# Ranks by comparison in the router, two residual tiles kept, zeros scattered behind the first gather, and four weight units outside the ring

## What was changed

- The router compares each value of a group of four with the other three and adds the results, which gives its place (ties go to the lower index). A place of 1 marks the group; places 1 and 2 within it mark the experts. The difference of the two logits comes from the masks.
- The tables are summed straight out of PSUM into integers; one more product adds the -1 to them. The row numbers to read, those to write, and the round count are announced one by one, in that order.
- Residual tiles 2 and 3 stay in the buffers the norm left them in, and are not read again. The scaling of all four follows the first rows' high part on ScalarE.
- The zeros come from the second gather's buffer, are scattered after gather 0, and gathers 1 and 2 wait until they have landed.
- Units 16 to 19 of each layer's 96 (gate and up of expert 3) land in four other buffers, three of them (layer 1) or all (layer 0) before the router. The ring skips them.
- The first six steps are written out on the sync, scalar and vector queues (before: two), and two fillers of TensorE are shorter.

```diff
+            for j in range(EPG):      # moe_dve, in place of the first_max steps
+                mark(tensor_tensor(beats[:, :, j, 0:j + 1], v[:, :, 0:j + 1], v[:, :, j:j + 1]..., ALU.is_ge))
+                if j < EPG - 1:
+                    mark(tensor_tensor(beats[:, :, j, j + 1:EPG], v[:, :, j + 1:EPG], v[:, :, j:j + 1]..., ALU.is_gt))
+            mark(nc.vector.tensor_reduce(rk.unsqueeze(3), beats, X, ALU.add))
+            mark(nc.vector.tensor_scalar(rt_ohg[:, w, :], rt_rk[:, w, 0:NG], 1.0, None, ALU.is_equal))
+            nc.vector.scalar_tensor_tensor(out=of_group(rt_Mb[:, w, :]), in0=place, scalar=2.5, in1=group,
+                                           op0=ALU.is_lt, op1=ALU.mult).then_inc(chosen, 1)
...
-                mark(nc.vector.tensor_copy(rt_rank[:, 0:NT + 1, :], ps_rank[:, 0:NT + 1, :]))
...
-                    own(nc.vector.tensor_copy(tab, ps_tab))
-                    own(nc.vector.tensor_tensor(tab[:, :, 1:2], tab[:, :, 0:1], tab[:, :, 1:2], ALU.add))
-                    own(nc.vector.tensor_scalar(idx[:, 0, :].unsqueeze(2), tab[:, :, 1:2], -1.0, None, ALU.add))
+                        for k in range(2):
+                            nc.vector.tensor_reduce(idx[:, k, :].unsqueeze(2), ps_tab[:, :, 0:2 + k], X, ALU.add
+                                                    ).then_inc(idx_ready[l], 1)
...
-                for n in range(TILES):
+                for n in range(2):
                     load_z(n)
...
                 gather(0)
+                pool.wait_ge(idx_ready[l], 2)
+                pool.indirect_dma_start(y_d[l], ... idx[:, 1, NE - 1:NE] ..., xg[:, 1, :], ...).then_inc(last_zero, 16)
+                nc.gpsimd.iota(token_no, ...).then_inc(pool_set, 1)
+                pool.wait_ge(last_zero, 16 * (l + 1))
                 gather(1)
                 gather(2)
...
+        aside_at = [... for v in (ysb[:, 1, :], wide[:, D:2 * D], beside, wide[:, 0:D])]
...
+                    if b == 1:        # load_moe, on the sync queue
+                        if l == 0:
+                            sp.wait_ge(o_full, NS)
+                        else:
+                            sp.wait_ge(go_full, GM)
+                            sp.wait_ge(ktok_done, GM + 1)
+                            sp.wait_ge(gated, TILES)
+                        for i in range(ASIDE - l):
+                            load_aside(l, i)
+                    if b == 3 and l:
+                        sp.wait_ge(rt_full, len(order) + TILES)
+                        load_aside(l, ASIDE - 1)
...
+                    act.wait_ge(aside_landed, 16 * ASIDE * (l + 1))   # hi_ahead, units 16 to 19
...
-                keep_busy(50)
+                keep_busy(50 if j < len(order) - 1 else 20)
...
-                keep_busy((30, 50)[t - TILES + 2])
+                keep_busy((30, 20)[t - TILES + 2])
```

More of the change, by code:

```diff
@@ L58 @@
 UNIT = 1024
+ASIDE = 4
+ASIDE_AT = 16
 U_Q = 0
@@ L108, in build_trunk @@
         slot_id = sb("slot_id", [P, P], BF16)
-        rev4 = sb("rev4", [P, EPG], F32)
+        minus = sb("minus", [1, NE, 3], BF16)
+        row_of = sb("row_of", [P, 1], F32)
         wgt = sb("wgt", [P, TILES + 1, 2], F32)
@@ L171, in build_trunk @@
         wide = weights_at[:, 2 * D:4 * D]
-        zeros = wide[:, 0:D]
         at_y = ((xg[:, 0, :], xg[:, 1, :]), (arena[:, 2 * D:3 * D], beside), (ysb[:, 0, :], ysb[:, 1, :]),
@@ L175, in build_trunk @@
         tables_at = 10 * D + KF * P
+        aside_at = [v.rearrange("p (k c) -> p k c", k=4) for v in (ysb[:, 1, :], wide[:, D:2 * D], beside, wide[:, 0:D])]
         diag = arena[:, tables_at:tables_at + D].rearrange("p (b k n) -> p b k n", b=TILES, k=2)
-        at_z = (zrow[:, 0, :], zrow[:, 1, :], ov_dn[0], ov_dn[1], arena[:, tables_at:tables_at + D])
+        at_z = [(ov_dn[0], ov_dn[1], zrow[:, 1 - l, :], zrow[:, l, :], arena[:, tables_at:tables_at + D])
+                for l in range(2)]
         take = carve()
@@ L229, in build_trunk, with aside, raw_no, raw_slot @@
         rstd_ready = sem("rstd_ready")
+        def aside(u):
+            r = u - (U_MOE0 if u < U_GV else U_MOE1) - ASIDE_AT
+            return r if 0 <= r < ASIDE else None
+        def raw_no(u):
+            return u - ASIDE * sum(u >= m + ASIDE_AT + ASIDE for m in (U_MOE0, U_MOE1))
+        def raw_slot(u):
+            return raw_no(u) % RING
+        def raw_count(u):
+            return 16 * (raw_no(u) // RING + 1)
+        def raw_free(u):
+            r = u - (U_MOE0 if u < U_GV else U_MOE1) - ASIDE_AT - ASIDE
+            return u - RING + 1 - (ASIDE if 0 <= r < RING else 0)
         def unit_src(u):
@@ L473, in all_stored, with moe_steps @@
             eng.wait_ge(last_zero, 16 * (l + 1))
[L475 to L479, removed]
+        def moe_steps(eng, step, own=2):
+            for b in range(own):
+                step(b)
+            with eng.Fori(0, (NE - 2 - own) // 4) as it:
                 turn[0] = it
-                for b in range(2, 6):
+                for b in range(own, own + 4):
                     step(b)
@@ L485, in moe_steps, with z_rows @@
             step(NE - 1)
-        def z_rows(n):
-            return at_z[n]
+        def z_rows(l, n):
+            return at_z[l][n]
         def y_rows(n, k):
@@ L552, in load_unit, with gu_src, load_aside @@
                 sp.dma_start(dst, src).then_inc(raw_landed[s], 16)
+            def gu_src(l, e, j):
+                w = (moe_w_gate, moe_w_up)[j % 2]
+                src = w[l].rearrange("e d f -> (e d) f")[bass.ds(e * D, D), :].rearrange("(p k) c -> p k c", k=KD)
+                return src[:, 4 * (j // 2):4 * (j // 2) + 4, :]
             def load_gu(l, s, e, j, ready):
                 sp.wait_ge(lo_done, ready)
[L557 to L560, removed]
+                sp.dma_start(w_raw[:, s, :].rearrange("p (k c) -> p k c", k=4), gu_src(l, e, j)
+                             ).then_inc(raw_landed[s], 16)
+            def load_aside(l, i):
+                sp.dma_start(aside_at[i], gu_src(l, 3, i)).then_inc(aside_landed, 16)
             def load_dn(l, s, e, f, ready):
@@ L571, in load @@
                 def load(kind, b, j, r):
-                    kind(l, (u0 + r) % RING, B(b), j, u0 + r - RING + 1 + 24 * turn[0])
+                    if aside(u0 + r) is None or b > 3:
+                        kind(l, raw_slot(u0 + r), B(b), j, raw_free(u0 + r) + 24 * turn[0])
                 def step(b):
                     r = step_unit(b)
+                    if b == 1:
[10 more added lines that the diff above has]
+                        load_aside(l, ASIDE - 1)
                     if b:
@@ L587, in load_moe @@
                     load(load_gu, 0, j, j)
-                moe_steps(sp, step)
+                moe_steps(sp, step, own=6)
                 for f in range(KF):
@@ L679, in load_z @@
                     t = moe_tiles(l)[n]
-                    pool.dma_start(z_rows(n)[:rows(t)], src[cols(t), :]).then_inc(comb_z[n % TILES], 16)
-                for n in range(TILES):
+                    pool.dma_start(z_rows(l, n)[:rows(t)], src[cols(t), :]).then_inc(comb_z[n % TILES], 16)
+                for n in range(2):
                     load_z(n)
                 nc.gpsimd.memset(xg[:], 0.0).then_inc(pool_set, 1)
-                pool.wait_ge(pool_set, 3 * l + 1)
+                pool.wait_ge(pool_set, 2 * l + 1)
                 pool.wait_ge(idx_ready[l], 1)
@@ L695, in moe_pool @@
                 gather(0)
+                pool.wait_ge(idx_ready[l], 2)
+                pool.indirect_dma_start(y_d[l], bass.IndirectOffsetOnAxis(
+                    ap=idx[:, 1, NE - 1:NE].bitcast(U32), axis=0), xg[:, 1, :], None, bounds_check=2 * L - 1,
+                    oob_is_err=False).then_inc(last_zero, 16)
+                nc.gpsimd.iota(token_no, [[1, (TILES + 1) * P]], base=0, channel_multiplier=0,
+                               allow_small_or_imprecise_dtypes=True).then_inc(pool_set, 1)
+                pool.wait_ge(last_zero, 16 * (l + 1))
                 gather(1)
@@ L811, in raw_unit @@
         def raw_unit(u):
-            raw = w_raw[:, u % RING, :]
+            if aside(u) is not None:
+                return aside_at[aside(u)]
+            raw = w_raw[:, raw_slot(u), :]
             if u < U_K:
@@ L888, in build_trunk @@
         rt_dg = rt_take(RTW, NG)
[L889 to L893, removed]
         rt_dm = rt_take(RTW, 1)
         rt_gt = rt_take(RTW, 1)
+        rt_beats = rt[:, rt_at[0]:rt_at[0] + 5 * RTW * EPG * EPG]
         rt_M = [rt_take(RTW, NE) for _ in range(2)]
-        rt_rank = rt_take(RTW + 1, NE)
+        rt_dM = rt_take(RTW, NE)
         rt_q = rt_take(RTW, NE)
@@ L1027, in hi_ahead @@
                 r = RING + 6 * b + j
-                s = (u0 + r) % RING
-                act.wait_ge(raw_landed[s], 16 * ((u0 + r) // RING + 1) + 48 * turn[0])
+                if aside(u0 + r) is not None:
+                    act.wait_ge(aside_landed, 16 * ASIDE * (l + 1))
+                else:
```

(92 more changed lines are left out.)

59 lines of the change are left out of this document (22 added, 37 removed).

## The computation

```python
def hier_moe(h, w_group, b_group, w_router, b_router, w_gate, w_up, w_down):
    t = h.reshape(-1, D)
    g_logits = (t @ w_group).astype(jnp.float32) + b_group.astype(jnp.float32)
    g_prob = jax.nn.softmax(g_logits, axis=-1)
    g_top, g_idx = lax.top_k(g_prob, 1)                      # 1 of 4 groups
    e_all = jnp.einsum('td,gde->tge', t, w_router).astype(jnp.float32) + b_router.astype(jnp.float32)
    e_logits = jnp.take_along_axis(e_all, g_idx[:, :, None], axis=1)[:, 0]
    e_top, e_idx = lax.top_k(jax.nn.softmax(e_logits, axis=-1), TOP_K)   # 2 of its 4 experts
    weight = g_top * (e_top / jnp.sum(e_top, axis=-1, keepdims=True))
    expert_id = g_idx * EXPERTS_PER_GROUP + e_idx
    combine = jnp.sum(jax.nn.one_hot(expert_id, N_EXPERTS, dtype=jnp.float32) * weight[..., None], axis=1)
    hid = jax.nn.silu(jnp.einsum('td,edf->tef', t, w_gate)) * jnp.einsum('td,edf->tef', t, w_up)
    y = jnp.einsum('tef,efd->td', hid * combine[:, :, None], w_down)
```

## The kernel as it stood

| | us |
|---|---|
| median of 3 runs | 930.27 (928.26 to 935.85) |
| the profiled execution, its own time | 932.01 |
| its span | 930.3 |
| TensorE busy | 850.0 (91%) |
| VectorE busy | 646.0 (69%) |
| ScalarE busy | 499.5 (54%) |
| chain of waits: waiting for gate weights from memory | 15% |
| chain of waits: VectorE, all of it | 15% |

### Profiler output for the unedited kernel

One profiled execution on the slowest core, in us unless ns is written; L12 is line 12 of the kernel. 1 busy time (PEld: TensorE's weight loads), 2 busy tenths in 40 slices (PEclk: granted clock), 3 DMA queues, 4 the chain that ended last, 5 costly groups with the idle time before them and its releaser, 6 DMA issues.

```text
span 930.3 us, 14638 instructions
## 1 busy us (share of the span) xinstructions
PE 850.0 (91%) x5242; PEld 715.9 (77%) x5242; DVE 646.0 (69%) x1199; ACT 499.5 (54%) x779; POOL 116.6 (13%) x144
## 2 busy tenths in 40 slices
PE   4999799989799999997899999998998799999994
PEld 4999688877778777775788998887887677777752
DVE  5325778875849888888874544356677488888837
ACT  5223456554358888884124654235333487888810
POOL 1500000000213222220000000001002122222200
PEclk8999799998889999998999999999998999999998
DMA  9922100012849999998612512136117499999852
GB/s 282 271 91 92 46 2 7 21 46 76 268 143 336 366 364 364 369 363 311 179 51 90 185 71 94 47 131 227 68 70 262 153 318 367 367 373 363 310 197 94
DMA packets 75523, 182.21 MB, mean 196 GB/s; under 512 B 11584, under 2 KB 31248, under 8 KB 75456
## 3 DMA queue, kind: packets, MB, share of 16 engines
q1 hardware_dynamic: 57440, 136.40, 42.4%
q0 software_dynamic: 13824, 32.04, 9.8%
q10 hardware_dynamic: 4192, 12.91, 3.6%
HBM read 170.42 MB, written 27.39 MB: 213 GB/s over the span
## 4 chain that ended last, share of the span: by engine, by line
PE 56%; DMA 20%; DVE 15%; issue 5%; ACT 4%; ACTq 0%; SPq 0%; DVEq 0%; POOL 0%; POOLq 0%
DMA w_raw<-in_moe_w_gate_dram 15%; PE bank L2025 14%; PE bank L2027 14%; PE bank L2026 14%; DVE w_lo L1549 3%; PE bank L2112 2%; ACT xT_hi L1044 1%; DVE w_lo L1313 1%; DMA arena<-r_d 1%; PE bank L2223 1%; DMA arena<-h_d,idx 1%; ACT w_hi L1031 1%; PE bank L2130 1%; PE bank L2539 1%; PE bank L2357 1%
## 5 line engine op out<-in xcount | busy, mean ns | idle before, releaser
L2025 PE MATMUL bank<-w_hi,xT_hi 128*128 128x512 f32 (+1 forms) x712 | 286.9, 403 | 8.1 <-DVE xT_lo L1713 3.8
L2027 PE MATMUL bank<-w_lo,xT_hi 128*128 128x512 f32 (+1 forms) x712 | 276.5, 388 | 0.0
L2026 PE MATMUL bank<-w_hi,xT_lo 128*128 128x512 f32 (+1 forms) x712 | 275.6, 387 | 0.0
L1549 DVE TENSOR_TENSOR w_lo<-w_raw,w_hi 128x1024 fp32r<-128x1024 f32 x182 | 216.3, 1220 | 8.4 <-ACT w_hi L1031 7.5
L1031 ACT ACTIVATE w_hi<-w_raw 128x1024 fp32r<-128x1024 f32 x182 | 189.7, 1059 | 28.2 <-DMA w_raw<-in_moe_w_gate_dram 15.1
L2025 PEld LDWEIGHTS bank<-w_hi,xT_hi 128*128 128x128 f32 x712 | 135.8, 191 | 35.7 <-DVE xT_lo L1713 4.3
L2027 PEld LDWEIGHTS bank<-w_lo,xT_hi 128*128 128x128 f32 x712 | 135.3, 190 | 28.6
L2026 PEld LDWEIGHTS bank<-w_hi,xT_lo 128*128 128x128 f32 x712 | 136.0, 191 | 24.0
L1313 DVE TENSOR_TENSOR w_lo<-w_raw,w_hi 128x1024 fp32r<-128x1024 f32 x64 | 75.2, 1220 | 57.5 <-ACT w_hi L931 57.5
L2025 PE MATMUL bank<-xT_hi,w_hi 128*128 128x264 f32 x304 | 88.8, 292 | 3.4 <-DVE xT_lo L1319 2.7
L2027 PE MATMUL bank<-xT_lo,w_hi 128*128 128x264 f32 x304 | 88.4, 291 | 0.0
(11 more groups left out here) (284 smaller groups left out, 1082.0 us busy)
## 6 DMA issues: line engine op xcount, KB each, us to landing
w_raw<-in_moe_w_gate_dram SPq DMA_DIRECT2D x64, 512.0 KB, 9.9
w_raw<-in_moe_w_up_dram SPq DMA_DIRECT2D x64, 512.0 KB, 10.1
w_raw<-in_moe_w_down_dram SPq DMA_DIRECT2D x64, 512.0 KB, 9.1
w_raw<-in_gla_w_in_dram SPq DMA_DIRECT2D x24, 512.0 KB, 7.5
arena<-y_d SPq DMA_DIRECT2D x16, 512.0 KB, 6.6
w_raw<-in_attn_w_in_dram SPq DMA_DIRECT2D x12, 512.0 KB, 7.4
h_d<-zrow ACTq DMA_DIRECT2D x10, 512.0 KB, 2.7
w_raw<-in_attn_w_out_dram SPq DMA_DIRECT2D x8, 512.0 KB, 8.5
```

What stands on the lines that cost most here:

```text
L1549: nc.vector.tensor_tensor(split_unit(w_lo, u), raw_unit(u), split_unit(w_hi, u).bitcast(F32), ALU.subtract).then_inc(lo_done, 1)
L2025: nc.tensor.matmul(acc, a_hi, b_hi, start=first, stop=False)
L2026: nc.tensor.matmul(acc, a_lo, b_hi, start=False, stop=False)
L2027: return nc.tensor.matmul(acc, a_hi, b_lo, start=False, stop=last)
```

## Measured

The kernel now needs 1.1% less time.

The changed kernel takes 923.19 us (median of 15 runs, 916.35 to 928.84), the kernel before 933.84 (15 runs, 928.26 to 936.36). The ratio is 0.9888, with a 95% interval of 0.9864 to 0.9912: 10.7 us faster, in the forecast direction, with the interval from 8 to 13 us. The profiled execution took 928.84 us, near the slow end of its kernel's runs; its span is 925.6 us, only 4.7 us under the span before.

What follows compares the result with a forecast made beforehand. Bounds: a serial VectorE chain ahead of each expert loop; inside it TensorE's own pace, later waits for weights. Sum 2 x (3.0 router + 5.5 weights - 0.5 new wait) = 16 us, to 914.5 us, range 909 to 922.

Steps and rivals of the forecast that it cites:

- The weights: Saturated stretch of the expert loop: four units landing early take out 2.1 MB, 5.9 us a layer, counted as 5.5.
- The router: VectorE chain ahead of each expert loop: five levels replace about twenty dependent operations, 3.0 us a layer net.
- The two kept residual tiles: Crowded stretch ahead of the gather: 1 MB less to move, worth some tenths.
- The zeros: Ahead of the second gather: 1.3 us to the scatter, then zeros and gather as two transfers like the first gather's 4.74.
- The new wait of the second gather: Second gather follows the landed zeros, landing about 11 us after first issue: just fits or costs up to 1 us a layer.
- The clock, kept for the way to a slower kernel: Colliding loads stall first experts, shorter TensorE filler lets the clock fall: 936 us; slower by over 1% had chance 0.04.

Runs made afterwards that it cites:

- three units of expert 3: Changed kernel with three side units in place of four, expert 3's first three (units 16 to 18), sync queue's first ten steps written out: 924.43 us.
- three of expert 6: Changed kernel with three side units, expert 6's (units 34 to 36), same buffers and loading time as the run with expert 3's: 918.95 us.
- the three kernels without side units: Changed kernel with no side units: otherwise as is, 925.48 us; zeros scattered in step 2 again, 929.26; only two steps written out, 925.60.
- the zeros late: Changed kernel without side units, zeros scattered in step 2 of the loop from a fourth buffer, gathers 1 and 2 not waiting for them: 929.26 us.
- two steps written out: Changed kernel without side units, only the first two steps written out on sync, scalar and vector queues, zeros still ahead of the loop: 925.60 us.

## Review

### Why the prediction missed its size, step by step

The forecast was 914.5 us (930.27 less 16 is 914.3), by 3.0 us a layer from the router, 5.5 from the four weight units that land early, and 0.5 lost to a new wait, with 909 to 922 as the range. The kernel became 10.7 us faster, at 923.19 us. The main cause of what was measured: the shorter router, about 5 us, the zeros' scatter out of the loop, 3.0 us, and only 1.5 to 2.0 us from the weight units, of which 11 were expected. That last term is where the forecast failed.

- **The weights, 11 us forecast: the step that failed.** It read "the saturated stretch carries 2.1 MB less". Here it does not. The DMA engines saturate 30 us after the first turn, and the four units (expert 3's) are used up just then. A raw slot comes free when a unit out of the ring has been split, and the side units free none; so the loads ran no further ahead, and the sync queue waited 7.1 us for a slot. In the stretch from 30 to 36 us after the first turn the DMA engines were busy for 0.55 of the time at 178 GB/s, where the kernel before moved 340. With the side units removed, the two loops took 288.1 us, against 286.6 and 286.1 with them in two traces (by the intervals without the first turn, whose clock was lower there, they are worth 2.0 and 2.5 us). The test of the cause moved them: with three units of expert 3 the loops took 286.9 us, with three of expert 6, with the same bytes, buffers and load times, 281.7 us, of which 4.5 us are the place and 0.7 a lower clock; the median of the whole kernel went from 924.43 to 918.95 us. The prediction had even said that "the weights start to limit only after some experts", and took 0.4 us off for it instead of asking whether the early units would still be there by then.
- **The router, 3.0 us a layer: right up to the gather, 2.4 us behind it.** With the choice made by comparisons the chain of VectorE got shorter as forecast. The gather goes out 2.9 us sooner after the first addition in layer 0 and 3.3 us in layer 1 (7.25 us where it was 10.52). Not all arrives: to the first rows' high part it is 2.4 and 3.2 us in layer 0 and 2.0 and 1.9 in layer 1 (two traces), 4.8 us on average in place of 6. In layer 1 the first gather took 5.57 and 5.68 us, 4.27 before; without side units it still took 5.04, so they are at most a part of it, and the rest stays open. The two kept residual tiles, some tenths forecast and not in the sum, were not tested alone; what they gave is inside these intervals.
- **The zeros: a gain that was not in the sum.** The forecast counted only what their new place could cost, and put the gain at nothing. Before, they were scattered in the third step of the loop (step 2), 299.7 us into the execution, in a stretch where the DMA engines were busy all the time. Put back there, in a kernel with no side units, they lengthened the two loops from 288.1 to 291.1 us. In the changed kernel they travel between 258 and 264 us, when the DMA engines are busy for 0.48 of the time, at 174 GB/s. The Trainium skill, in "DMA: Bandwidth & Descriptors", Rules for kernel authors, says that transfers issued from different engines run on the same 16 DMA engines and interleave; by that rule a scatter of GpSimd takes its time from the weights of the sync queue, and these two kernels agree with it (291.1 and 288.1 us). How much of the 3.0 us is bytes and how much is the scattered form was not separated.
- **The new wait of the second gather, 0.5 us a layer forecast: nothing.** Without side units, with this wait and without it, the second expert's rows are ready 6.3 us after the first's, in both layers.
- **The clock, kept for the way to a slower kernel: a small loss in layer 1.** Here is TensorE's timeline of the changed kernel there (start us, us, instruction, idle time before it in brackets):

```profile
726.16 1.16 PE L2264 MATMUL bank<-ident,arena 128*128 128x128 f32 x8 [3.15 <-DMA arena<-h_d,idx]
727.15 2.11 PE L2179 MATMUL bank<-tri,ones 128*128 128x128 bf16 x20
729.69 0.80 PE L2064 MATMUL bank<-w_hi,xT_hi 128*128 128x512 f32 x1 [0.42 <-DVE xT_lo L1708]
```

  And the kernel before at the same place:

```profile
729.85 1.16 PE L2223 MATMUL bank<-ident,arena 128*128 128x128 f32 x8 [2.79 <-DMA arena<-h_d,idx]
730.85 1.28 PE L2140 MATMUL bank<-tri,ones 128*128 128x128 bf16 x20
733.38 0.50 PE L2025 MATMUL bank<-w_hi,xT_hi 128*128 128x512 f32 x1 [1.26 <-DVE xT_lo L1669]
```

  TensorE idles longer for the late gather, twenty filler products take 2.11 us in place of 1.28, and the first real one 0.80 in place of 0.50. The granted clock from 726.1 to 730.7 us was 0.64 of full speed, so most of it was at 1.2 GHz; from 729.8 to 733.8 us in the kernel before it was 1.00. It goes with the 0.5 us between 6.33 and 6.81. A lower clock at this place (0.50 to 0.64) stands in layer 1 of six of the seven traces with the shorter filler, but not at the same instructions. In the three kernels without side units the eight products that turn the rows take 1.97 us in place of 1.16 and the first real one 0.50, so the loss falls ahead of the loop; with three units of expert 3 both are slow. The seventh trace (three units of expert 6), with its first gather back at 4.27 us and 1.85 us of idle time, has none. The wait alone does not decide: without side units TensorE idled 2.62 us, less than the 2.79 of the kernel before, and had the lower clock. Whether the shorter filler does was not isolated.
- **The base.** The three runs before the prediction gave 930.27 us, fifteen gave 933.84. The 3.6 us between them are part of the distance from 914.5 to 923.19.

The terms that the traces bear out add up to 9.6 us (4.8 for the router, 3.0 for the zeros, 1.8 for the side units, the small clock loss inside them), and the time fell by 10.7, with an interval of 8 to 13. Each rests on one trace of the kernel before.

### What to carry to other kernels

Bytes landed ahead of a stretch limited by transfers help only if the ring's slots let the transfers run on meanwhile: find the moment when the waits for data begin, and give the side buffers to what is used from then on, not to what is used first. Ask of every transfer in a saturated stretch, small ones too, whether it could run in an idle one. Where two traces of one kernel differ by more than the term in question, compare intervals between fixed instructions and not spans.

### What the runs showed of the hardware that was not expected

The stage ahead of the router of layer 0 moves by 7 us between executions of one kernel. Stretch tables of the changed kernel's two traces, the one of 928.84 us first:

```profile
190.00:217.00 27.00, 24.89 (x174) 21.06 (x175) 15.72 (x50) 14.21 (x38) 0.54 (x1) 0.87 0.08 30
217.00:232.00 15.00, 13.89 (x70) 11.32 (x69) 8.39 (x14) 5.01 (x7) 0.53 (x1) 0.77 0.62 211
```

```profile
190.00:217.00 27.00, 24.44 (x201) 20.11 (x200) 18.14 (x53) 14.81 (x36) 0.46 (x1) 1.00 0.13 39
217.00:232.00 15.00, 13.89 (x74) 11.68 (x74) 10.57 (x14) 7.75 (x9) 0.53 (x1) 1.00 0.92 336
```

The granted clock was 0.87 and 0.77 of full speed in one and 1.00 in the other (a mean of stretches at 2.4 and 1.2 GHz), and the first router instruction started at 248.49 and 241.59 us. The other kernels have the same program up to there, but for the side units' loads, and line up roughly by the same two numbers: 1.00 and 1.00 with the zeros late (241.74 us), 1.00 and 0.77 with two steps written out (244.03), 0.94 and 0.77 with three units of expert 3 (246.13) and, in its own program, in the kernel before (246.04), 0.87 and 0.89 with three of expert 6 (248.10), 0.87 and 0.77 without side units (248.30). The two traces of the changed kernel are 9.4 us apart in span, and this stage holds 6.9 of them. What decides how long the clock stays low there, no run here shows.
